# Token halves in X, early residual and sub-keys, and weights by column block in an eight-core encoder layer

## Chip, cores and metric

The kernel runs on all 8 cores of one Trainium2 chip. Each core computes 128 of the 1024 tokens and needs nothing from the others. The metric is the device time of the slowest core in microseconds, as the median of several runs.

## What is computed

One layer over x (1, 1024, 1024) in float32: a mixer of two halves (a gated linear recurrence, and differential attention), W_out, a residual, then a product-key expert layer, and a final norm. Cut to what matters:

```python
n1 = rmsnorm(h, norm_mix_w)
proj = n1 @ w_in                                  # 1024 x 3584: F, Q, I, G, DQ, DK, DV
mixed = concat(hgrn2_group(...), diff_attention_group(...))
h = h + mixed @ w_out
n2 = rmsnorm(h, norm_ffn_w)
qh = n2 @ w_query                                 # 8 heads x 256
s1, s2 = qh[..., :128] @ sub_keys[:, 0].T, qh[..., 128:] @ sub_keys[:, 1].T
# top 16 of each, top 16 of their 256 sums: 16 experts for each token and head
act = gelu(einsum('thkd,td->thk', u[idx], n2))
h = h + einsum('thk,thkd->td', softmax(top_s) * act, v[idx])
out = rmsnorm(h, norm_final_w)
```

u and v have 16384 rows of 1024 floats each.

## The kernel before

Each core lays its own 128 tokens first and those ahead of it behind them, and projects all 1024 tokens, since keys, values and the recurrence need them. The product with w_in is done in three passes of fp32r (high and low parts of both factors: XH, XL, WH, WL), in seven sections of 512 columns (F, Q, I, DQ, DK, G, DV), and each section in eight k-chunks. A chunk of w_in is a DMA of 256 KB into WRAW (`load_w`, line 275); ScalarE casts it to WH (`split`, line 603), and VectorE or GpSimd subtracts to WL (lines 833, 1113). SP issues the load of a chunk as soon as the chunk before it in that place has been split.

The order of the work is written out by hand for each engine, and each engine runs its instructions strictly in order. SP's queue is what the change touches most. After the last load of w_in it does this (lines 293 to 306):

- it waits for DV group 3 (the last that reads the first 512 tokens of X), then loads w_out in two halves of 2 MB each into WO[0] and WO[1], which lie over XH and XL; both raise one semaphore, wo_in;
- it waits for all projections and loads block 0 of w_q (2 MB) into WQ[0], over WL;
- it waits for the last transposition of attention (at_tr) and loads SUB, 1 MB of sub-keys;
- it waits for the product of attention with the values (at_o) and loads XN (own tokens, the residual), ffn_w and fin_w (512 KB each), which all raise x_own_in, and then block 1 of w_q;
- it waits for the whole product with w_out (wo_done) and loads blocks 2 and 3 of w_q.

Between those loads the compute goes as follows. PE runs DV's groups 0 to 3 with the four heads' scores between them (line 485), DV's groups 4 to 7 with the transpositions of the probabilities (line 496), then turns HG (line 509), multiplies probabilities and values (line 517), and multiplies by w_out in two parts of four k-chunks (`project_out`, lines 529, 530, 534). ScalarE takes DV's groups out of PSUM (line 615), copies the turned probabilities to AT (line 708), and casts w_out to WOH in `split_out` (line 718): part 0 after AT of head 1, part 1 after AT of head 3. GpSimd subtracts part 0 to WOL (line 1136), and VectorE part 1 (line 975), before it makes MTL, the low part of the mixed rows (line 970), for which PE waits. VectorE then waits for x_own_in to reach 48 and adds the residual in two halves (line 990). PE turns H (line 547), and runs `queries(h)` (lines 561 and 570), which wait for wq_in[h // 2] and, for head 0, sub_in. VectorE's `picks` finds the experts.

The last stage has 128 slots, 16 for each of 8 heads. For a slot GpSimd issues one indirect DMA (line 1148) that gathers for each of the 128 tokens one row of 8 KB (u and v side by side) into one of eight UV tiles. VectorE takes the dot product with N2 (line 1089), ScalarE makes gelu, coefficient and a diagonal matrix DIAG (lines 764, 767, 770), and PE adds DIAG times the v half into two banks (line 582). The gather of slot n waits for PE's work on slot n - 8 (fma). The first gather waits for wo_done, as UV lies over WO, and for the first eight places of head 0 (`first_picks`, line 1049). Between slots stand the queries and picks of later heads:

```python
steps = [("queries", 0), ("queries", 1), ("picks", 0), ("queries", 2), ("picks", 1)]
for h in range(PEER_HEADS):
    steps += [("slot", h * TOPK + k) for k in range(TOPK // 2)]
    if h + 3 < PEER_HEADS:
        steps.append(("queries", h + 3))
    steps += [("slot", h * TOPK + k) for k in range(TOPK // 2, TOPK)]
    if h + 2 < PEER_HEADS:
        steps.append(("picks", h + 2))
```

## Time and profile before

| | us |
|---|---|
| median of 3 runs, slowest core | 714.85 |
| lowest and highest of the runs | 712.71, 717.31 |
| profiled execution: span of its slowest core (core 7); no other time is given for it | 722.3 |
| profiled execution: spans of all cores | 694.5 to 722.3 |
| PE, VectorE, ScalarE, GpSimd busy (core 7) | 569.9, 376.7, 265.1, 191.0 |
| DMA of core 7 | 170.70 MB, of them 134.23 MB by the gathers' queue (q0) and 36.07 MB by SP's (q1) |

The profile is of one execution, and its page is that of the slowest core. Its engine shares are means over stages that have different limits, so the stages are read one by one: the chain says which wait ended last, the windows say what the DMA moved meanwhile. "Share" in a window or queue row is the mean busy share of the core's 16 DMA engines.

### The profile page before, as it was taken

How to read it: one execution, taken by the hardware profiler on the slowest of the kernel's cores; microseconds unless marked ns; L12 is line 12 of the kernel's file. 1: busy time of each engine (PE TensorE's matmuls, PEld its weight loads, DVE VectorE, ACT ScalarE, POOL GpSimd, SP SyncE). 2: the span in 40 equal slices, each digit the busy share in tenths (PEclk: the TensorE clock that was granted, in tenths of full speed). 3: DMA queues.
4: the chain of work that ended last, by engine and by line, in shares of the span. 5: the costliest groups of instructions: out<-in, count | busy, mean ns of one | idle time of the engine just before them, and what ended most of it. 6: DMA issues, size and time to landing. Idle time of an engine off the chain costs nothing.

```text
span 722.3 us, 6338 instructions; the slowest of 8 cores (694.5 to 722.3 us)
## 1 busy us (share of the span) xinstructions
PE 569.9 (79%) x2060; PEld 361.6 (50%) x2060; DVE 376.7 (52%) x788; ACT 265.1 (37%) x618; POOL 191.0 (26%) x166
## 2 busy tenths in 40 slices
PE   8999999999999998724686849747758586496666
PEld 7878878988866786611432515324224132132222
DVE  3745952456375424752367474374573654844344
ACT  5835224510264362212144332342343343332334
POOL 4103101411040050303142324323333334153330
PEclk9868888888999999969698979989989979799999
DMA  8903401600040759999879999999999999999994
GB/s 228 307 13 102 132 0 45 190 0 1 1 117 1 165 133 285 228 294 348 289 261 334 334 341 346 336 333 332 347 343 334 337 331 350 342 329 347 338 360 201
DMA packets 37377, 170.70 MB, mean 236 GB/s; under 512 B 3936, under 2 KB 4448, under 8 KB 20960
## 3 DMA queue, kind: packets, MB, share of 16 engines
q0 software_dynamic: 18576, 134.23, 53.8%
q1 hardware_dynamic: 18768, 36.07, 18.7%
q8 instruction: 16, 0.26, 0.2%
q14 instruction: 17, 0.14, 0.1%
HBM read 169.76 MB, written 0.52 MB: 236 GB/s over the span
## 4 chain that ended last, share of the span: by engine, by line
DMA 46%; PE 32%; DVE 10%; issue 4%; ACT 4%; SPq 2%; POOL 2%; DVEq 0%; ACTq 0%; POOLq 0%
DMA UV<-uv,IDX 38%; PE PS L582 9%; PE PS L325 9%; PE PS L327 8%; DMA WO<-w_out 3%; DMA fin_w<-norm_fin 2%; DMA XRAW<-x_t 2%; DMA WRAW<-w_in 1%; POOL UV L1148 1%; DVE JUNK L1089 1%; DVE SSQ L807 1%; PE PS L445 1%; DVE WL L833 1%; PE PS L433 1%; PE PS L517 1%
## 5 line engine op out<-in xcount | busy, mean ns | idle before, releaser
L582 PE MATMUL PS<-UV,DIAG 128*128 128x512 f32 x512 | 255.0, 643 | 131.5 <-ACT DIAG L770 131.4
L1089 DVE SCALAR_TENSOR_TENSOR JUNK<-UV,N 128x1024 f32<-128x1024 f32 x128 | 155.4, 1226 | 191.4 <-DMA UV<-uv,IDX 190.1
L582 PEld LDWEIGHTS PS<-UV,DIAG 128*128 128x128 f32 x512 | 97.9, 202 | 284.8 <-ACT DIAG L770 192.6
L1148 POOL DMA_INDIRECT UV<-uv,IDX x127 | 132.3, 1042 | 293.6 <-PE PS L582 256.8
L764 ACT ACTIVATE GELU<-DOT 128x1 f32<-128x1 f32 x128 | 25.9, 202 | 201.4 <-DVE JUNK L1089 201.3
L1113 POOL TENSOR_TENSOR WL<-WRAW,WH 128x512 fp32r<-128x512 f32 x26 | 36.9, 1422 | 135.7 <-ACT WH L603 135.6
L327 PE MATMUL PS<-WH,XH 128*128 128x512 f32 x152 | 64.3, 423 | 2.1 <-DVE WL L833 1.0
L327 PE MATMUL PS<-WL,XH 128*128 128x512 f32 x152 | 62.8, 413 | 0.0
L327 PE MATMUL PS<-WH,XL 128*128 128x512 f32 x152 | 62.7, 413 | 0.0
L770 ACT ACTIVATE DIAG<-consts,COEF 128x128 f32<-128x128 f32 x128 | 51.6, 404 | 4.2
L833 DVE TENSOR_TENSOR WL<-WRAW,WH 128x512 fp32r<-128x512 f32 x30 | 32.2, 1112 | 36.0 <-ACT WH L603 36.0
L325 PE MATMUL PS<-XH,WH 128*128 128x512 f32 x96 | 42.2, 440 | 0.8 <-DVE XL L795 0.8
L325 PE MATMUL PS<-XL,WH 128*128 128x512 f32 x96 | 41.2, 429 | 0.0
L325 PE MATMUL PS<-XH,WL 128*128 128x512 f32 x96 | 41.0, 428 | 0.0
L767 ACT ACTIVATE COEF<-GELU,GW 128x1 f32<-128x1 f32 x128 | 38.0, 297 | 4.2
L603 ACT CAST WH<-WRAW 128x512 fp32r<-128x512 f32 x56 | 33.5, 621 | 14.9 <-DMA WRAW<-w_in 12.2
L327 PEld LDWEIGHTS PS<-WH,XH 128*128 128x128 f32 x152 | 31.0, 204 | 13.5 <-issue 3.8
L327 PEld LDWEIGHTS PS<-WL,XH 128*128 128x128 f32 x152 | 31.0, 204 | 6.4
L327 PEld LDWEIGHTS PS<-WH,XL 128*128 128x128 f32 x152 | 31.1, 204 | 5.6
L561 PEld LDWEIGHTS PS<-HWT,WQ 128*128 128x128 f32 x256 | 30.7, 197 | 3.4 <-issue 3.4
L561 PE MATMUL PS<-HWT,WQ 128*128 128x128 f32 x256 | 30.9, 280 | 0.3 <-DVE HWT L993 0.3
L325 PEld LDWEIGHTS PS<-XH,WH 128*128 128x128 f32 x96 | 20.7, 215 | 5.1 <-DVE XL L795 1.3
(211 smaller groups left out, 593.1 us busy)
## 6 DMA issues: line engine op xcount, KB each, us to landing
WRAW<-w_in SPq DMA_DIRECT2D x56, 256.0 KB, 5.4
WQ<-w_q SPq DMA_DIRECT2D x4, 2048.0 KB, 26.2
XRAW<-x_t SPq DMA_DIRECT2D x16, 256.0 KB, 10.3
WO<-w_out SPq DMA_DIRECT2D x2, 2048.0 KB, 18.0
UV<-uv,IDX POOLq DMA_INDIRECT x127, 18.5
SUB<-sub_t SPq DMA_DIRECT2D x1, 1024.0 KB, 18.4
...
```

The lines of the kernel that those rows point to most:

```text
L325: mm = pe.matmul(bank(group_bank(n)), w[:, h * P:(h + 1) * P], x[:, half(ts)], start=first, stop=last)
L327: mm = pe.matmul(bank(group_bank(n)), x[:, g * P:(g + 1) * P], w, start=first, stop=last)
L561: mm = pe.matmul(tiles(4 + h % 2)[:, a, :], WQ[h // 2][:, k, ms], HWT[:, k, :], start=k == 0, stop=k == KD - 1)
L582: mm = pe.matmul(bank(2 + i), DIAG[n % 4][:, :], UV[n % RING][:, D + i * 512:D + (i + 1) * 512], start=False, stop=n == SLOTS - 1)
L603: act.copy(WH[:, c % KD, :], WRAW[:, c % KD, :]).then_inc(w_hi, 1)
L764: link(act.activation(GELU[:, ns], DOT[:, ns], ACT.Gelu_apprx_tanh))
L767: link(act.activation(COEF[:, ns], GELU[:, ns], ACT.Copy, scale=GW[:, ns]))
L770: act.activation(DIAG[n % 4][:, :], ident, ACT.Copy, scale=COEF[:, ns]).then_inc(diag, 1)
L833: dve.tensor_tensor(WL[:, k, :], WRAW[:, k, :], WH[:, k, :].bitcast(F32), ALU.subtract).then_inc(w_lo["dve"], 1)
L1089: dve.scalar_tensor_tensor(out=JUNK[n % 2][:, :], in0=UV[n % RING][:, 0:D], scalar=1.0, in1=N2[:, :], op0=ALU.mult, op1=ALU.mult, accum_ou ...
L1113: pool.tensor_tensor(WL[:, k, :], WRAW[:, k, :], WH[:, k, :].bitcast(F32), ALU.subtract).then_inc(w_lo["pool"], 1)
L1148: pool.indirect_dma_start(UV[n % RING][:, :], None, uv, bass.IndirectOffsetOnAxis(ap=IDX[:, n:n + 1], axis=0)).then_inc(uv_in[n % RING], 16)
```

## The change

X's high and low parts are laid out with the token half outermost, [P, 2, KD, 512], so that each half is one contiguous 16 KB of a partition. WO and WOL become tiles of one such half and lie over the first halves; WQ[2] and WQ[3] lie over the second halves. XN, ffn_w and the sub-keys (now two tiles, each with its own semaphore) get addresses that are free after the recurrence's last mask and DK's last evacuation, and SP loads them right behind the last load of w_in. All of w_q is issued after the projections, blocks 1 to 3 after at_tr. fin_w is loaded alone, after at_o, with a semaphore of its own that VectorE waits for at the end. The two halves of w_out raise a semaphore each. On the host `columns` stores w_in, w_out and w_q by blocks of 512 columns, in which a partition's eight k-rows lie side by side. UV, Y, YJ, DAJ, MTL, QT and DIAG move to other addresses. What is left out of the diff below are the same matmuls, casts and subtractions with the new indices, and the declarations of the semaphores.

```diff
--- before.py
+++ after.py
@@ -145,7 +145,7 @@
-        XH, XL = at("XH", 16, [P, KD, T], F32R), at("XL", 48, [P, KD, T], F32R)
+        XH, XL = at("XH", 16, [P, 2, KD, 512], F32R), at("XL", 48, [P, 2, KD, 512], F32R)
@@ -170,23 +170,23 @@
-        DAJ = at("DAJ", 188, [P, 512])
+        DAJ = at("DAJ", 192, [P, 512])
...
-        MTH, MTL = at("MTH", 168, [P, KD, P], F32R), at("MTL", 192, [P, KD, P], F32R)
-
-        WO = [at(f"WO{i}", 16 + 32 * i, [P, KD, T]) for i in range(2)]
-        WOL = [at(f"WOL{i}", 16 + 32 * i, [P, KD, T], F32R) for i in range(2)]
+        MTH, MTL = at("MTH", 168, [P, KD, P], F32R), at("MTL", 188, [P, KD, P], F32R)
+
+        WO = [at(f"WO{i}", 16 + 32 * i, [P, KD, 512]) for i in range(2)]
+        WOL = [at(f"WOL{i}", 16 + 32 * i, [P, KD, 512], F32R) for i in range(2)]
...
-        XN, ffn_w, fin_w = (at(n, 144 + 4 * i, [P, D]) for i, n in enumerate(("XN", "ffn_w", "fin_w")))
+        XN, ffn_w, fin_w = (at(n, kb, [P, D]) for kb, n in ((196, "XN"), (200, "ffn_w"), (144, "fin_w")))
...
-        WQ = [at(f"WQ{i}", kb, [P, KD, 512]) for i, kb in enumerate((96, 172, 112, 80))]
-        SUB = at("SUB", 8, [P, 16, P])
-        QT = [at(f"QT{i}", 4 + i, [P, 2, P]) for i in range(2)]
-        DIAG = [at(f"DIAG{i}", 6 + i / 2, [P, P]) for i in range(4)]
+        WQ = [at(f"WQ{i}", kb, [P, KD, 512]) for i, kb in enumerate((96, 172, 32, 64))]
+        SUB = [at(f"SUB{i}", kb, [P, 8, P]) for i, kb in enumerate((12, 4))]
+        QT = [at(f"QT{i}", 8 + i, [P, 2, P]) for i in range(2)]
+        DIAG = [at(f"DIAG{i}", 10 + i / 2, [P, P]) for i in range(4)]
@@ -200,15 +200,16 @@
-        UV = [at(f"UV{i}", 16 + 8 * i, [P, 2 * D]) for i in range(RING)]
-        Y, YJ = at("Y", 80, [P, D]), at("YJ", 84, [P, D])
+        UV = [at(f"UV{i}", kb, [P, 2 * D]) for i, kb in enumerate((16, 24, 48, 56, 80, 88, 112, 120))]
+        Y, YJ = at("Y", 96, [P, D]), at("YJ", 100, [P, D])
@@ -272,7 +273,7 @@
-                sp.dma_start(WRAW[:, k, :], w_in[:, k, s * 512:(s + 1) * 512]).then_inc(w_raw_in[k], 16)
+                sp.dma_start(WRAW[:, k, :], w_in[:, s, k, :]).then_inc(w_raw_in[k], 16)
@@ -290,20 +291,23 @@
                 wait_all(sp, low_parts(c - KD))
                 load_w(c)
 
+            sp.wait_ge(hg_mask, HEADS)
+            for dst, src in ((XN, x_n), (ffn_w, norm_ffn)):
+                sp.dma_start(dst[:, :], src).then_inc(x_own_in, 16)
+            sp.dma_start(SUB[1][:, :, :], sub_t[:, 1, :, :]).then_inc(sub_in[1], 16)
+            who, count = evacuated(GROUP[DK_, 7])
+            sp.wait_ge(out_of[who], count)
+            sp.dma_start(SUB[0][:, :, :], sub_t[:, 0, :, :]).then_inc(sub_in[0], 16)
             sp.wait_ge(proj_done, GROUP[DV_, 3] + 1)
             for i in range(2):
-                sp.dma_start(WO[i][:, :, 0:512], w_out[:, :, half(i)]).then_inc(wo_in, 16)
+                sp.dma_start(WO[i][:, :, :], w_out[:, i, :, :]).then_inc(wo_in[i], 16)
             sp.wait_ge(proj_done, len(GROUPS))
-            sp.dma_start(WQ[0][:, :, :], w_q[:, :, 0:512]).then_inc(wq_in[0], 16)
-            sp.wait_ge(at_tr, HEADS)
-            sp.dma_start(SUB[:, :, :], sub_t).then_inc(sub_in, 16)
+            for i in (0, 1, 2, 3):
+                if i == 1:
+                    sp.wait_ge(at_tr, HEADS)
+                sp.dma_start(WQ[i][:, :, :], w_q[:, i, :, :]).then_inc(wq_in[i], 16)
             sp.wait_ge(at_o, 1)
-            for dst, src in ((XN, x_n), (ffn_w, norm_ffn), (fin_w, norm_fin)):
-                sp.dma_start(dst[:, :], src).then_inc(x_own_in, 16)
-            for i in range(1, 4):
-                if i == 2:
-                    sp.wait_ge(wo_done, 2)
-                sp.dma_start(WQ[i][:, :, :], w_q[:, :, i * 512:(i + 1) * 512]).then_inc(wq_in[i], 16)
+            sp.dma_start(fin_w[:, :], norm_fin).then_inc(fin_in, 16)
@@ -561,13 +566,13 @@
-                if h == 0:
-                    pe.wait_ge(sub_in, 16)
+                if h % 4 == 0:
+                    pe.wait_ge(sub_in[h // 4], 16)
...
-                    mm = pe.matmul(tiles(6 + h % 2)[:, a, :], QT[h % 2][:, a, :], SUB[:, 2 * h + a, :], start=True, stop=True)
+                    mm = pe.matmul(tiles(6 + h % 2)[:, a, :], QT[h % 2][:, a, :], SUB[h // 4][:, 2 * (h % 4) + a, :], start=True, stop=True)
@@ -710,12 +715,13 @@
                 if part == 0:
-                    act.wait_ge(wo_in, 32)
                     wait_all(act, low_parts(7 * KD - 1))
                 else:
                     act.wait_ge(proj_done, len(GROUPS))
                 for i in range(2):
-                    act.copy(WOH[part][:, :, half(i)], WO[i][:, 4 * part:4 * part + 4, 0:512]).then_inc(wo_hi, 1)
+                    if part == 0:
+                        act.wait_ge(wo_in[i], 16)
+                    act.copy(WOH[part][:, :, half(i)], WO[i][:, 4 * part:4 * part + 4, :]).then_inc(wo_hi, 1)
@@ -984,7 +990,7 @@
-            dve.wait_ge(x_own_in, 48)
+            dve.wait_ge(x_own_in, 32)
@@ -1094,6 +1100,7 @@
+            dve.wait_ge(fin_in, 16)
             dve.wait_ge(y_sq, 1)
@@ -1165,6 +1172,10 @@
+    def columns(a):
+
+        return np.ascontiguousarray(rows(a).reshape(P, KD, -1, 512).transpose(0, 2, 1, 3))
+
@@ -1178,8 +1189,8 @@
-        "w_in": rows(w_in[0]), "w_out": rows(w_out[0]), "w_q": rows(peer_w_query[0]),
-        "sub_t": np.ascontiguousarray(np.asarray(peer_sub_keys)[0].reshape(16, KEYS, P).transpose(2, 0, 1)),
+        "w_in": columns(w_in[0]), "w_out": columns(w_out[0]), "w_q": columns(peer_w_query[0]),
+        "sub_t": np.ascontiguousarray(np.asarray(peer_sub_keys)[0].reshape(16, KEYS, P).transpose(2, 0, 1).reshape(P, 2, 8, KEYS)),
```

## Rows read from the trace of the kernel before

**Rows 1.** The page of core 7: its span line, and the chain by engine and by line.
```profile
span 722.3 us, 6338 instructions; the slowest of 8 cores (694.5 to 722.3 us)
...
DMA 46%; PE 32%; DVE 10%; issue 4%; ACT 4%; SPq 2%; POOL 2%; DVEq 0%; ACTq 0%; POOLq 0%
DMA UV<-uv,IDX 38%; PE PS L582 9%; PE PS L325 9%; PE PS L327 8%; DMA WO<-w_out 3%; DMA fin_w<-norm_fin 2%; DMA XRAW<-x_t 2%; DMA WRAW<-w_in 1%; POOL UV L1148 1%; DVE JUNK L1089 1%; DVE SSQ L807 1%; PE PS L445 1%; DVE WL L833 1%; PE PS L433 1%; PE PS L517 1%
```

**Rows 2.** Span and mean granted TensorE clock of three of the eight cores.
```profile
core 0: 695.9 us, clock 0.940
...
core 6: 709.8 us, clock 0.898
core 7: 722.3 us, clock 0.899
```

**Rows 3.** The chain of core 7 in order of time: start us, us, what.
```profile
274.24 11.18 DMA fin_w<-norm_fin
...
287.72 3.82 PE PS L561 x32
...
297.89 1.11 POOL UV L1148
```

**Rows 4.** The timeline of core 7 from 250 to 286 us, from W_out's casts on.
```profile
257.54 3.72 ACT L718 CAST WOH<-WO 128x2048 fp32r<-128x2048 f32 x2 [6.35 <-DMA WO<-w_out]
...
259.53 9.10 POOL L1136 TENSOR_TENSOR WOL<-WO,WOH 128x2048 fp32r<-128x2048 f32 x2 [45.92 <-ACT WOH L718]
...
272.90 0.68 DVE L970 TENSOR_TENSOR MTL<-PS,MTH 128x512 fp32r<-128x512 f32 x1
...
273.63 1.19 PE L534 MATMUL PS<-WOH,MTL 128*128 128x512 f32 x4 [0.72 <-DVE MTL L970]
...
283.38 1.07 PE L534 MATMUL PS<-WOH,MTL 128*128 128x512 f32 x4
285.44 1.29 DVE L990 TENSOR_TENSOR H<-PS,XN 128x512 f32<-128x512 f32 x2 [6.09 <-DMA fin_w<-norm_fin]
```

**Rows 5.** W_in's last load in the chain; WO's readers and its two loads.
```profile
204.26 4.63 DMA WRAW<-w_in
...
L975 DVE TENSOR_TENSOR WOL<-WO,WOH x2: 2279/3231/4183, 266.6 to 270.7; 128x2048 fp32r<-128x2048 f32 x2
...
DMA to landing us min/median/max: 14.6/18.0/21.4
```

**Rows 6.** Windows of core 7; behind the engines: clock, DMA share, GB/s.
```profile
258.00:264.00 6.00, 5.72 (x33) 4.63 (x32) 0.00 (x0) 5.78 (x6) 4.47 (x1) 1.00 0.01 1
264.00:298.00 34.00, 29.57 (x202) 25.86 (x201) 17.29 (x39) 11.22 (x22) 4.74 (x3) 1.00 0.95 235
...
355.00:370.00 15.00, 13.02 (x54) 8.35 (x53) 7.23 (x11) 5.72 (x20) 4.28 (x4) 0.91 0.56 174
...
711.00:722.30 11.30, 5.64 (x12) 2.07 (x12) 4.13 (x8) 5.70 (x14) 0.00 (x0) 0.88 0.19 72
```

**Rows 7.** Packets, MB, share: cores 7, 6 (298:356), its gathers, core 7 400:600, 299:306.
```profile
q1 hardware_dynamic: 1516, 3.04, 22.5%
...
q1 hardware_dynamic: 505, 1.00, 6.4%
...
L1148 POOL DMA_INDIRECT UV<-uv,IDX x127: 932/937/1960, 298.5 to 677.5; - x127
...
q0 software_dynamic: 9280, 67.57, 99.1%
...
q1 hardware_dynamic: 624, 1.26, 72.0%
q0 software_dynamic: 84, 0.67, 27.8%
```

**Rows 8.** One slot's matmuls on core 7 at either level of the clock.
```profile
329.77 1.98 PE L582 MATMUL PS<-UV,DIAG 128*128 128x512 f32 x4 [1.24 <-ACT DIAG L770]
...
345.57 3.78 PE L582 MATMUL PS<-UV,DIAG 128*128 128x512 f32 x4 [4.76 <-ACT DIAG L770]
```

More of the change, by code:

```diff
@@ L313, in _, with passes @@
         def _(pe):
-            def passes(k):
-                return ((WH[:, k, :], XH[:, k, :]), (WH[:, k, :], XL[:, k, :]), (WL[:, k, :], XH[:, k, :]))
+            def passes():
+                return (WH, XH), (WH, XL), (WL, XH)
             def product(n, k):
                 s, g = GROUPS[n]
-                for j, (w, x) in enumerate(passes(k)):
+                for j, (w, x) in enumerate(passes()):
                     first, last = k == 0 and j == 0, k == KD - 1 and j == 2
@@ L324, in product @@
                         h, ts = feature_tile(s, g)
-                        mm = pe.matmul(bank(group_bank(n)), w[:, h * P:(h + 1) * P], x[:, half(ts)], start=first, stop=last)
+                        mm = pe.matmul(bank(group_bank(n)), w[:, k, h * P:(h + 1) * P], x[:, ts, k, :], start=first, stop=last)
                     else:
-                        mm = pe.matmul(bank(group_bank(n)), x[:, g * P:(g + 1) * P], w, start=first, stop=last)
+                        mm = pe.matmul(bank(group_bank(n)), x[:, g // 4, k, g % 4 * P:(g % 4 + 1) * P], w[:, k, :], start=first,
+                                       stop=last)
                 return mm
@@ L367, in _ @@
             for k in range(KD):
-                for j, (w, x) in enumerate(passes(k)):
+                for j, (w, x) in enumerate(passes()):
                     if j == 0:
@@ L376, in _ @@
                     for n in range(FIRST):
-                        mm = pe.matmul(bank(group_bank(n)), w[:, n * P:(n + 1) * P], x[:, half(0)],
+                        mm = pe.matmul(bank(group_bank(n)), w[:, k, n * P:(n + 1) * P], x[:, 0, k, :],
                                        start=k == 0 and j == 0, stop=k == KD - 1 and j == 2)
@@ L529, in project_out @@
                         pe.matmul(bank(i), MTH[:, k, :], WOH[part][:, j, half(i)], start=k == 0, stop=False)
-                        pe.matmul(bank(i), MTH[:, k, :], WOL[i][:, k, 0:512], start=False, stop=False)
+                        pe.matmul(bank(i), MTH[:, k, :], WOL[i][:, k, :], start=False, stop=False)
                     pe.wait_ge(mt_lo, part + 1)
@@ L794, in low_tokens @@
                 dve.wait_ge(xh, i * KD + k + 1)
-                dve.scalar_tensor_tensor(out=XL[:, k, half(i)], in0=XRAW[:, k, half(i)], scalar=mix_w[:, k:k + 1],
-                                         in1=XH[:, k, half(i)].bitcast(F32), op0=ALU.mult, op1=ALU.subtract).then_inc(xl, 1)
+                dve.scalar_tensor_tensor(out=XL[:, i, k, :], in0=XRAW[:, k, half(i)], scalar=mix_w[:, k:k + 1],
+                                         in1=XH[:, i, k, :].bitcast(F32), op0=ALU.mult, op1=ALU.subtract).then_inc(xl, 1)
             for k in range(KD):
@@ L974, in _ @@
                 dve.wait_ge(wo_hi, 2 + i + 1)
-                dve.tensor_tensor(WOL[i][:, 4:8, 0:512], WO[i][:, 4:8, 0:512], WOH[1][:, :, half(i)].bitcast(F32),
+                dve.tensor_tensor(WOL[i][:, 4:8, :], WO[i][:, 4:8, :], WOH[1][:, :, half(i)].bitcast(F32),
                                   ALU.subtract).then_inc(wo_lo[1], 1)
@@ L1135, in _ @@
                 pool.wait_ge(wo_hi, i + 1)
-                pool.tensor_tensor(WOL[i][:, 0:4, 0:512], WO[i][:, 0:4, 0:512], WOH[0][:, :, half(i)].bitcast(F32), ALU.subtract
+                pool.tensor_tensor(WOL[i][:, 0:4, :], WO[i][:, 0:4, :], WOH[0][:, :, half(i)].bitcast(F32), ALU.subtract
                                    ).then_inc(wo_lo[0], 1)
```

11 lines of the change are left out of this document (6 added, 5 removed).

## Prediction

> **What bounds the kernel now.** I read the spans of the cores first, then the shares of the chain, then the chain in order of time between the last projection and the first gather, then windows and queue bytes of the DMA. The chain [rows 1] gives 46% of the span to DMA and 38% to the gathers of UV alone: the last 57% of the execution is 128 gathers of 1.05 MB through a ring of eight. Spans differ a lot between cores [rows 2]: cores 6 and 7 had a lower mean granted clock (0.898 and 0.899, the others 0.93 to 0.94) and end last, at 709.8 and 722.3 us. So the time is theirs. What the reader is to see in the rest is a budget for core 7: first gather issued at 297.9 [rows 3], 134.23 MB of rows at a steady 67.57 MB in 200 us, 338 GB/s [rows 7], and 11.3 us from the end of the bulk of the transfers to the end of the span [rows 6].
>
> That budget can be checked. Between 298 and 356 us the load queue of core 7 (q1) still moved 3.04 MB of W_q beside the gathers [rows 7]. 297.9 + (134.23 + 3.04)/0.338 + 11.3 = 297.9 + 406.1 + 11.3 = 715.3. The span is 722.3, so 7.0 us are missing; they are the dip of rows 6: from 355 to 370 us the engines were busy 0.56 and moved 174 GB/s, 15 x (1 - 174/338) = 7.3 us lost. Core 6 with 1.00 MB left over and first gather at 298.5 [rows 7]: 298.5 + 135.23/0.338 + 11.3 = 709.9 against 709.8 measured, with no dip. So the stage is bound by transfers, and three things set its end: when it starts, what other bytes stand in it, and whether the ring ever runs dry.
>
> **Early loads (residual XN, ffn_w, both halves of SUB).** Removed: the wait of H. In the chain the load of fin_w takes 11.18 us to 285.42 [rows 3], and VectorE was idle 6.09 us for it before the first H [rows 4], although W_out's product was done at 284.45 (the last row of PE there) and its half 0 some 2.7 us sooner. After the change fin_w is no longer in that wait. Added: four issues on SP (0.3 to 0.5 us each) behind the last W_in load, which is issued by about 205 [rows 5], with two waits (hg_mask, DK group 7) that are over by then: all DK groups are evacuated before the DV products, which need the last W_in load. Behind them on SP's queue stand only W_out's loads, which wait for a matmul at 235 anyway: cost 0 there. The DMA moves these 2.1 MB in 6 us while it is nearly idle. What can be hurt is the last W_in load, in the chain with 4.63 us at 204.26 [rows 5]: nothing lost if loads of one queue are served in order, up to 2.1/0.338 = 6.2 us if they all go ahead of it. W_out's two loads, issued 0.65 us apart, landed after 14.6 and 21.4 us [rows 5], that is one after the other; I take 0.
>
> **W_out: two semaphores, contiguous blocks.** Its issue does not move: the old tile already used only the half that is free after DV group 3. The first cast needed both halves: ScalarE was idle 6.35 us until 257.54 [rows 4]. Now it starts with half 0 (issued at 235.4, landed 14.6 later) at 251.2 (257.54 - 6.35), where ScalarE's idle time began, and the second cast starts at 257.5 at the latest. PE itself hardly waits there: it is busy with DV groups 6 and 7 until 262.8, so the value matrix product starts 0.3 us earlier only. The gain is one step on. GpSimd's two subtractions ran from 259.5 to 268.6 and VectorE's from 266.6 to 273.0 beside them, 4.18 us for the first and 2.28 for the second [rows 5]; MTL came at 272.90 and PE waited for it until 273.63 [rows 4]. With GpSimd done by 264.1 and VectorE at 2.28 each from 265.8, MTL comes at 270.4, before PE asks at 272.4: 1.1 us more. W_out's product then ends at 283.05 in place of 284.45.
>
> **Sum up to the first gather.** H's second half is added at 283.1 to 283.8, before at 286.04 to 286.73; PE starts the queries at about 284.7, before at 287.72 [rows 3]. All behind is unchanged, so the first gather is issued at 295.0: 2.9 us gained (no less than 1.4, the chain's part, even if H had no wait; 4 at the most if W_out's loads land much sooner). W_q's block 0 is needed at 284.7 and is issued at 262.0 as before, and the first 2 MB of W_out took 14.6 us [rows 5]: even three more would do.
>
> **W_q: blocks 1 to 3 behind block 0 at once.** Before, block 1 waited for the value product (271), blocks 2 and 3 for wo_done (284.5). Now all four, 8.4 MB, and fin_w's 0.5 MB stand in the queue from 263. Before, the loads moved at 235 GB/s from 264 to 298, at a busy share of 0.95 [rows 6]. At that rate 8.9 MB from 264 to 295 leave 8.9 - 31 x 0.235 = 1.6 MB for the gather stage in place of 3.04. How fast blocks of 16 KB per partition go is not in the trace. Bounds: 235 GB/s as now, or 338 as the 8 KB rows of the gathers. From 299 to 306 us q1 moved 1.26 MB in a share of 72% (250 GB/s of its own time) and q0 0.67 MB in 27.8% (344) [rows 7], which says that packets of 2 KB cost more per byte. SUB, contiguous like the new blocks, was moved in whole 8 KB pieces, so the new ones will be larger too. I take 300 GB/s: 8.9 MB end at 293.7, nothing is left, but then the DMA idles until the first gather's bytes at 297.0 (2.0 us from issue to bytes, as the first of W_q's bytes: issued at 262.0, and next to nothing moved up to 264 [rows 6]). At 235 the 1.6 MB cost 4.7 - 2.0 = 2.7 us more.
>
> The Trainium skill speaks against the faster blocks (DMA: Bandwidth & Descriptors, "Why small descriptors are slow"): the engine pays about 3 cycles for a packet over its 32-byte beats, which for 2 KB is 3 in 67. An estimate from it: 235 would become 246 GB/s, and 1.3 MB would be left. The rows at 250 against 344 show more than that, though beside other traffic. I keep it as a rival below, with its time worked out from rows.
>
> **The dip.** On core 7 the gathers of slots 0 to 7 landed late beside W_q (slot 6 reached PE at 345.57 [rows 8], 48 us after the first gather); the next seven came in a burst while PE and ScalarE were in queries(3), and the ring was refilled too late. Without the 3 MB the first eight are down by 297 + 8 x 3.1 = 322 and the refill starts with slot 0. VectorE ends picks(1) near 311.5 (314.4 less 2.9), so slot 0 is done by PE at about 319 and the ring is refilled 3 us before it is empty. Bounds 0 (core 6) and 7 us; I take 2.
>
> **UV's, Y's and the small tiles' new addresses, w_in by column block.** A W_in load still takes 128 pieces of 2 KB, 112 KB apart: 0, at most the spread of the present ones. UV waits for wo_done as before: 0. The wait of VectorE on fin_w before Y is over 400 us early: 0.
>
> **Sum.** Core 7: 295.0 + 2.0 + 134.23/0.338 (397.1) + 2 + 11.3 = 707.4, against 722.3: -14.9. Core 6: 298.5 - 2.9 + 2.0 + 397.1 + 11.3 = 706.0, against 709.8: -3.8. The profiled execution shows only its span, 722.3, which is 7.5 us over the median of 714.85; so in the ordinary run the last core had not all of core 7's dip and leftover. I take the middle of the two gains, 9.4, and put the median at 705.5 us (-1.3%).
>
> **Rivals.** (a) The blocks load no faster, 235 to 246 GB/s, and 1.3 to 1.6 MB stay in the gather stage: 2.7 us more, 708.2. For it: the engines were busy 0.95 while 235 GB/s moved [rows 6], so it may be the memory's pace with several cores loading and not the packets'. Against: 250 and 344. Chance 0.25. (b) Full gain: loads gone, no dip anywhere, and the ordinary run is like core 7's: 714.85 - 16.9 = 698. Against: core 6 had no dip to lose. Chance 0.14. (c) Nothing: the gain up to the first gather is given back because the last W_in loads share the DMA with 2.1 MB of early loads: -9.4 + 6.2 = 711.5. Chance 0.10. (d) Slower: TensorE at 1.2 GHz. A slot takes PE 1.98 us at the full clock and 3.78 at the half one [rows 8]; a gather takes the DMA 3.1. With all eight slots waiting for PE at its restart, the granted clock decides: under 0.64 (1.98/3.1) PE becomes the bound of the ring and each slot costs up to 0.68 us more. Over 32 slots that is 22 us, and 705.5 + 22 = 727 us. Before, the clock was half after the gaps and rose within two or three slots. Chance 0.05. My forecast has 0.46.
>
> **Numbers.** Predicted 705.5 us; the range goes from rival (b) less its 2 us of uncertainty to (c): 696 to 712. About 1% (7.1 us) is what a measurement of this kernel can tell from no change. Faster by over 1% means under 707.7: the forecast for most of its chance (0.38), half of (a) (0.12) and (b) (0.14): 0.64. Within 1%: 0.30. Slower: 0.06.
>
> **What would show it.** Right: no wait of H for a load, H's first half about 2.7 us before its second; ScalarE's first W_out cast without a DMA wait; GpSimd's W_out subtractions over before VectorE's begin, these at 2.3 us each; q1 with fewer than 1 MB after the first gather; no 15 us window under 300 GB/s among the slots. Wrong: W_in's last loads longer than 4.6 us, a gather rate below 338, a granted clock under 0.64 for tens of us after the first slot, or cores 6 and 7 with another clock in the projections, which moves the time by more than the change.

## The result and the profile after

The changed kernel took 704.06 us (median of 12 runs, 700.61 to 712.12), the kernel before 713.8 us (median of 12, 709.96 to 717.31): ratio 0.986, 95% interval 0.9838 to 0.9881, 9.7 us faster. On the chip of the f and g kernels below most executions had one die (cores 0 to 3 or 4 to 7) at a lower clock and took some 15 us more, so there I give executions without that as "clean", and for profiles the mean span of the cores of dies without it. The profiled execution took 703.37 us, its slowest core, core 6, 701.4. Spans, and with them the mean granted clock of cores 6 and 7, first, after the change (before: [rows 2]):

```profile
core: us from the first to the last instruction, mean granted TensorE clock
core 0: 687.7 us, clock 0.945
...
core 6: 701.4 us, clock 0.926
core 7: 696.6 us, clock 0.924
```

The chain that ended last, on the page after (before: [rows 1]). DMA went from 46% of the span to 37% and fin_w from 2% to nothing. But the chain is followed through one of two engines that wait for each other in the ring, so 9% of it is not 9% of time.

```profile
span 701.4 us, 6340 instructions; the slowest of 8 cores (687.7 to 701.4 us)
...
PE 44%; DMA 37%; DVE 12%; issue 3%; ACT 3%; POOL 1%; SPq 0%; DVEq 0%; ACTq 0%; POOLq 0%
```

The loads of w_out and the readers of its tiles on core 6 after the change: duration in ns (least, median, most), then start of the first and the last in us. The last line is the time from issue to landing of the two loads. GpSimd starts its second half at 247.9 and is done at 252.5, before VectorE begins at 256.0, so that both of VectorE's take 2.28; before, the first took 4.18 beside GpSimd [rows 5].

```profile
L724 ACT CAST WOH<-WO x4: 1902/1906/1911, 241.3 to 255.8; 128x2048 fp32r<-128x2048 f32 x4
L303 SPq DMA_DIRECT2D WO<-w_out x2: 327/380/434, 225.6 to 226.0; - x2
L1143 POOL TENSOR_TENSOR WOL<-WO,WOH x2: 4585/4600/4615, 243.3 to 247.9; 128x2048 fp32r<-128x2048 f32 x2
L981 DVE TENSOR_TENSOR WOL<-WO,WOH x2: 2284/2288/2291, 256.0 to 258.2; 128x2048 fp32r<-128x2048 f32 x2
...
DMA to landing us min/median/max: 10.2/12.6/15.0
```

Its timeline a little later (start, duration; in brackets idle time ahead and what ended it). H's two halves are added 3.1 us apart, each behind PE's product and neither behind a load; before, both waited for fin_w [rows 4]. MTL at 260.44 is ready before PE asks for it at 262.77.

```profile
260.44 0.68 DVE L976 TENSOR_TENSOR MTL<-PS,MTH 128x512 fp32r<-128x512 f32 x1
...
262.77 1.22 PE L539 MATMUL PS<-WOH,MTL 128*128 128x512 f32 x4
...
271.89 0.69 DVE L996 TENSOR_TENSOR H<-PS,XN 128x512 f32<-128x512 f32 x1 [2.88 <-PE PS L539]
...
274.97 0.69 DVE L996 TENSOR_TENSOR H<-PS,XN 128x512 f32<-128x512 f32 x1 [2.39 <-PE PS L539]
```

Windows of core 6: the 30 us before the first gather (issued at 286.6), the first and second 20 us of the gather stage, and its steady part. The columns are as in [rows 6]. The last figure is GB/s.

```profile
256.60:286.60 30.00, 27.93 (x175) 24.60 (x174) 14.83 (x39) 7.95 (x20) 0.02 (x1) 0.91 0.81 271
286.60:306.60 20.00, 8.17 (x38) 5.19 (x37) 18.92 (x72) 5.81 (x15) 7.72 (x8) 0.73 0.85 253
306.60:326.60 20.00, 19.00 (x66) 10.13 (x65) 8.89 (x16) 5.95 (x20) 8.19 (x8) 0.93 0.98 334
...
366.60:666.60 300.00, 208.99 (x532) 90.65 (x531) 157.13 (x374) 103.15 (x316) 103.95 (x97) 0.93 0.99 336
```

And the gathers' queue in the 80 us from the first gather on (packets, MB, share). q1, the queue of the loads, has no row there: nothing of W_q is left, where [rows 7] had 3.04 and 1.00 MB.

```profile
q0 software_dynamic: 3450, 25.18, 95.3%
```

So the budget of the kernel has two terms that became shorter, and I took both on all eight cores: from W_out's issue to the first gather, 61.6 us before and 60.0 after (59.0 on cores 0 to 3; 61.0 on cores 4 to 7, where the granted clock of core 6 fell to 0.83 in the ten us from 265.6 on), and from there to the end 418.5 before and 414.2 after. The third is W_out's issue itself: 215.7 to 225.6 us after, and before 215.7 to 220.5 on six cores but 234.5 and 235.4 on cores 6 and 7. There the granted clock was 0.81 for over 100 us of the projections, as this window of core 7 before has it (core 7 after: 0.96).

```profile
70.00:120.00 50.00, 49.63 (x198) 41.04 (x198) 28.05 (x47) 13.93 (x22) 4.62 (x3) 0.81 0.21 61
```

This comes with either kernel: in the profiles of f1 and g2 below, cores 4 to 7 have 0.81 in the same stretch too, with W_out's issue at 233 to 238 us. So the 21 us between the two profiled spans are no measure of the change.

On the six other cores of before the clock was not lowered, and compared with them the third term moved the wrong way. From the end of SP's last issue of a W_in load to the issue of W_out it took 29.6 us before in their mean, and 31.3 after in the mean of all eight. The 2.1 MB of early loads are issued right behind that W_in load and moved beside it. On core 6 after the change the chain has 6.37 us for it, where [rows 5] has 4.63:

```profile
191.19 6.37 DMA WRAW<-w_in
...
192.10 0.42 SPq L296 DMA_DIRECT2D XN<-x_n  x1
```

### The profile page after: what moved, and what is told of

It reads as the page before. It is cut to its first block, busy times and chain, and to the rows that moved or that the text cites. A ratio compares the mean times of both kernels' runs of the same rounds, so it can differ in the third digit from the quotient of the medians.

```text
span 701.4 us, 6340 instructions; the slowest of 8 cores (687.7 to 701.4 us)
## 1 busy us (share of the span) xinstructions
PE 557.6 (79%) x2060; PEld 349.8 (50%) x2060; DVE 378.9 (54%) x788; ACT 263.4 (38%) x618; POOL 193.8 (28%) x166
## 4 chain that ended last, share of the span: by engine, by line
PE 44%; DMA 37%; DVE 12%; issue 3%; ACT 3%; POOL 1%; SPq 0%; DVEq 0%; ACTq 0%; POOLq 0%
DMA UV<-uv,IDX 35%; PE PS L587 11%; PE PS L331 11%; PE PS L329 9%; PE PS L382 4%; DVE WL L839 2%; DVE JUNK L1095 1%; PE PS L490 1%; PE PS L450 1%; PE PS L522 1%; PE PS L438 1%; DMA XRAW<-x_t 1%; DMA WRAW<-w_in 1%; ACT DIAG L776 1%; DVE PROD L872 1%
## 5 line engine op out<-in xcount | busy, mean ns | idle before, releaser
L1155 POOL DMA_INDIRECT UV<-uv,IDX x127 | 134.2, 1057 | 285.0 <-PE PS L587 241.4
L331 PE MATMUL PS<-WH,XH 128*128 128x512 f32 x152 | 61.8, 407 | 5.9 <-DVE WL L839 3.4
L331 PE MATMUL PS<-WL,XH 128*128 128x512 f32 x152 | 60.4, 397 | 0.0
L331 PE MATMUL PS<-WH,XL 128*128 128x512 f32 x152 | 60.2, 396 | 0.0
L329 PE MATMUL PS<-XH,WH 128*128 128x512 f32 x96 | 38.9, 406 | 0.0
L329 PE MATMUL PS<-XH,WL 128*128 128x512 f32 x96 | 38.0, 396 | 0.0
L329 PE MATMUL PS<-XL,WH 128*128 128x512 f32 x96 | 38.0, 396 | 0.0
L331 PEld LDWEIGHTS PS<-WH,XH 128*128 128x128 f32 x152 | 29.1, 191 | 17.8 <-issue 7.6
L331 PEld LDWEIGHTS PS<-WH,XL 128*128 128x128 f32 x152 | 29.2, 192 | 5.4
L566 PEld LDWEIGHTS PS<-HWT,WQ 128*128 128x128 f32 x256 | 29.6, 192 | 2.6 <-issue 2.6
L801 DVE SCALAR_TENSOR_TENSOR XL<-XRAW,mix_w,XH 128x512 fp32r<-128x512 f32 x16 | 16.9, 1082 | 12.7 <-ACT XH L639 11.6
## 6 DMA issues: line engine op xcount, KB each, us to landing
WRAW<-w_in SPq DMA_DIRECT2D x56, 256.0 KB, 5.6
XRAW<-x_t SPq DMA_DIRECT2D x16, 256.0 KB, 10.0
WO<-w_out SPq DMA_DIRECT2D x2, 2048.0 KB, 12.6
```

The costliest lines, as they stand in the source:

```text
L329: mm = pe.matmul(bank(group_bank(n)), w[:, k, h * P:(h + 1) * P], x[:, ts, k, :], start=first, stop=last)
L331: mm = pe.matmul(bank(group_bank(n)), x[:, g // 4, k, g % 4 * P:(g % 4 + 1) * P], w[:, k, :], start=first, stop=last)
L566: mm = pe.matmul(tiles(4 + h % 2)[:, a, :], WQ[h // 2][:, k, ms], HWT[:, k, :], start=k == 0, stop=k == KD - 1)
L1155: pool.indirect_dma_start(UV[n % RING][:, :], None, uv, bass.IndirectOffsetOnAxis(ap=IDX[:, n:n + 1], axis=0)).then_inc(uv_in[n % RING], 16)
```

## The experiments

My theory was the prediction's: three edits of order (residual and sub-keys early, W_q at once, W_out's halves apart) each bring their part, and the storage by block helps the loads. The rival that grew out of the two terms above: the storage alone does it, and the order is along for the ride. Twelve kernels, in three sets; each set ran on one chip. The chips differ in the steady gather rate (335 GB/s with the change and the e kernels, 338 on the chip of f and g, as in the trace of before), so the stage is compared only within a chip.

In the table, "to gather" is W_out's issue to the first gather, "stage" from there to the end, "left" the MB that other loads moved in the stage's first 80 us, "first 20" the GB/s of its first 20 us: each a mean over eight cores of the profiled execution. "Cores" is the mean span of clean cores over all executions; of before it was 700.3 in the set of f and 701.2 in that of g. The 61.2 of f4 comes from two cores with a clock of 0.81 ahead of the first gather (67.6); the other six have 59.0.

| kernel | chip | to gather | stage | left | first 20 | cores |
|---|---|---|---|---|---|---|
| before | its own trace | 61.6 | 418.5 | 1.9 | 289 | |
| before | f, g | | | | | 700.3, 701.2 |
| before | e | | | | | 705.4 |
| changed | first | 60.0 | 414.2 | 0 | 282 | 696.5 |
| e1_strided | e | 59.0 | 417.5 | 1.2 | 301 | 698.4 |
| e2_wq_late | e | 59.0 | 414.4 | 0.5 | 297 | 695.3 |
| e3_both_late | e | 59.0 | 414.6 | 0.7 | 310 | 695.6 |
| e4_slots_first | e | 59.1 | 414.4 | 0 | 280 | 694.4 |
| f1_before_blocks | f, g | 59.0 | 411.8 | 1.0 | 325 | 690.9 |
| f2_win_rows | f, g | 59.0 | 410.5 | 0 | 292 | 691.3 |
| f3_pad | f, g | 59.0 | 411.3 | 0 | 288 | 689.8 |
| f4_extra | f, g | 61.2 | 421.3 | 4.1 | 315 | 700.1 |
| g1_blocks_again | f, g | 59.0 | 411.5 | 0.9 | 326 | 689.3 |
| g2_changed_again | f, g | 59.0 | 411.3 | 0 | 282 | 690.3 |
| g3_strided_wq_late | f, g | 59.1 | 416.8 | 1.7 | 289 | 695.0 |
| g4_best | f, g | 59.0 | 410.6 | 0.4 | 303 | 690.4 |

**W_out and W_q stored by rows again, all else as changed.**

```diff
-                sp.dma_start(WO[i][:, :, :], w_out[:, i, :, :]).then_inc(wo_in[i], 16)
+                sp.dma_start(WO[i][:, :, :], w_out[:, :, half(i)]).then_inc(wo_in[i], 16)
-                sp.dma_start(WQ[i][:, :, :], w_q[:, i, :, :]).then_inc(wq_in[i], 16)
+                sp.dma_start(WQ[i][:, :, :], w_q[:, :, i * 512:(i + 1) * 512]).then_inc(wq_in[i], 16)
```

> The changed kernel with w_out and w_q stored and read as before (2 KB pieces, 4 and 8 KB apart), all else as changed. Theory (the contiguous blocks made the loads fast enough to be over before the first gather): the last of W_q lands after the first gather is issued, q1 has 0.5 to 2 MB in the gather stage, W_out's second half lands after some 16 to 21 us in place of 12 to 16, and the kernel is 1 to 4 us slower than the changed one (705 to 708). Rival (rate set by the memory, not by the pieces): landing times and bytes as in the changed kernel, no difference.

Measured: 709.03 us (7 runs, 706.15 to 734.0), before 712.54 on the same chip, ratio 0.993 (0.9902 to 0.9959). The bytes left and the landings were as expected, the time 1 us over. Of the gain in the mean span (10 to 11 us with blocks, from 705.4 to 694.4 and 695.3) 7.0 remain. This is what it costs on core 5. The landing of W_q's four loads:

```profile
DMA to landing us min/median/max: 15.9/24.7/56.2
```

And the busy share of its DMA engines in tenths, and their GB/s, in 40 slices of 2 us from the first gather on (281.5), with the bytes of its queues:

```profile
DMA  7999999999899899944899998999717998999999
GB/s 213 247 341 298 314 358 347 327 357 344 307 332 345 274 373 345 336 165 129 305 332 328 299 274 332 356 373 332 254 57 197 381 348 291 356 295 274 324 373 344
...
q0 software_dynamic: 3123, 22.83, 83.9%
q1 hardware_dynamic: 620, 1.47, 7.6%
```

One block of W_q needed 56.2 us to land, and the transfers dip twice: 165 and 129, then 254, 57 and 197. Against 338 that is 2 us x (0.51 + 0.62 + 0.25 + 0.83 + 0.42) = 5.3 us. With 1.47/0.335 = 4.4 us for the bytes it makes 9.7; this core's stage is 422.6 (704.1 less 281.5) against 414.4 with blocks, 8.2 more. The dip of [rows 6] is back with a strided W_q in the stage, though W_q was issued at once.

In the dips the DMA engines are idle (4 and 4 tenths busy, then 7, 1 and 7), so it is the ring that has run dry. At the second one GpSimd waits from 332.12 to 339.91 for PE, which had gone into queries(3) before its next slots:

```profile
330.74 3.73 PE L566 MATMUL PS<-HWT,WQ 128*128 128x128 f32 x32
...
331.18 0.94 POOL L1155 DMA_INDIRECT UV<-uv,IDX  x1 [1.53 <-PE PS L587]
339.91 1.40 POOL L1155 DMA_INDIRECT UV<-uv,IDX  x1 [7.79 <-PE PS L587]
```

That is the mechanism that the prediction gave for core 7 before. It can be counted on all cores: of the 60 us that begin 20 us behind the first gather, the engines were idle 3.4 us before, 2.3 in e1, 1.1 in g3 below, and 0.5 to 0.6 with every kernel that has blocks.

**Blocks, but W_q 1 to 3 as late as before; then also the residual late.**

```diff
-            for i in (0, 1, 2, 3):
-                if i == 1:
-                    sp.wait_ge(at_tr, HEADS)
-                sp.dma_start(WQ[i][:, :, :], w_q[:, i, :, :]).then_inc(wq_in[i], 16)
+            sp.dma_start(WQ[0][:, :, :], w_q[:, 0, :, :]).then_inc(wq_in[0], 16)
...
+            for i in (1, 2, 3):
+                if i == 2:
+                    sp.wait_ge(wo_done, 2)
+                sp.dma_start(WQ[i][:, :, :], w_q[:, i, :, :]).then_inc(wq_in[i], 16)
```

> The changed kernel with blocks 1 to 3 of w_q issued as before: block 1 after the value product, blocks 2 and 3 after the whole product with w_out. Theory (bytes in the gather stage cost their time at 338 GB/s): 2 to 3 MB of q1 in the gather stage, 6 to 9 us more in it, less the DMA idle time that the changed kernel has now before and during its first gathers (3 to 6 us): 2 to 5 us slower than changed, 706 to 709. Rival (the transfers of W_q fill time in which the ring waits anyway): no difference, 703 to 705.

Measured: 701.94 us (5 runs, 700.13 to 703.07), ratio 0.9841 (0.9815 to 0.9868). The second kernel takes this and moves XN and ffn_w back too:

```diff
-            for dst, src in ((XN, x_n), (ffn_w, norm_ffn)):
-                sp.dma_start(dst[:, :], src).then_inc(x_own_in, 16)
...
-            sp.dma_start(fin_w[:, :], norm_fin).then_inc(fin_in, 16)
+            for dst, src in ((XN, x_n), (ffn_w, norm_ffn), (fin_w, norm_fin)):
+                sp.dma_start(dst[:, :], src).then_inc(x_own_in, 16)
...
-            dve.wait_ge(x_own_in, 32)
+            dve.wait_ge(x_own_in, 48)
```

> As the kernel with late W_q, and in addition XN, ffn_w and fin_w loaded together after the value product, with the wait of the residual on all three, as before; sub-keys stay early. Theory: the residual waits for fin_w again by 0 to 4 us on each core, and 1 MB more stands in the queue: 3 to 5 us slower than the kernel with late W_q, about 710 to 713. Rival (the wait of the residual is hidden because the gather stage is bound by the sum of bytes): 1.0 MB more at 338 GB/s, 3 us slower whatever the residual waits.

Measured: 702.26 us (5 runs, 700.44 to 715.87), ratio 0.9849 (0.982 to 0.9878). Both expectations missed: they had some 2 to 5 and then 3 to 5 us more, and neither kernel loses anything, with 0.5 and 0.7 MB left in the stage. In the second H waits for no load on any core, though fin_w is in its wait again: the queue ahead of it now empties in time. With blocks, both edits of order are worth nothing.

**The first picks behind the first slots.** With every gather down early, I looked for a new dip: picks(1) stands between the first gathers and slot 0, and the first refill of the ring waits for slot 0.

```diff
-            steps = [("queries", 0), ("queries", 1), ("picks", 0), ("queries", 2), ("picks", 1)]
+            steps = [("queries", 0), ("queries", 1), ("picks", 0), ("queries", 2)]
...
+                if h == 0:
+                    steps.insert(len(steps) - TOPK // 2 + 3, ("picks", 1))
```

> The changed kernel with slots 0 to 2 put ahead of picks(1) in the order that all engines follow. In the changed kernel the DMA share falls to 0.84 to 0.91 between 20 and 40 us after the first gather, since slot 0 waits on VectorE for picks(1), which ends 17 us after the first gather, and the ring is refilled late. Theory (that dip is the new loss): it goes, the stage from first gather to end is 2 to 5 us shorter than 414 us, 699 to 702. Rival (the dip is made up by faster transfers later, or it is the half clock of TensorE at its restart): less than 1 us.

Measured: 701.04 us (5 runs, 699.06 to 701.88), ratio 0.9836 (0.981 to 0.9862). GpSimd on core 6: the ninth gather, the first refill, is issued 13.11 us after the first.

```profile
279.07 1.11 POOL L1157 DMA_INDIRECT UV<-uv,IDX  x1 [32.18 <-DVE IDX L1057]
...
292.18 0.93 POOL L1157 DMA_INDIRECT UV<-uv,IDX  x1 [3.01 <-PE PS L589]
```

In the changed kernel that distance is 23.67:

```profile
286.58 1.11 POOL L1155 DMA_INDIRECT UV<-uv,IDX  x1 [34.10 <-DVE IDX L1055]
...
310.25 0.93 POOL L1155 DMA_INDIRECT UV<-uv,IDX  x1 [13.79 <-PE PS L587]
```

Ten us earlier, and the stage is 414.4 against 414.2. The expectation had misplaced the low DMA share: 0.84 to 0.91 is that of the first 20 us, and from 20 to 40 us it is 0.98 to 1.00. The ring did not need the earlier refill: the eight gathers of the ring last some 25 us from their first bytes, so it had not run dry at 310.25 either. The theory of a new dip falls, and of the prediction's last 2 us of dip nothing is left to find.

**The kernel before, with W_out and W_q stored by block and nothing else.** The tiles, waits and order stay.

```diff
-                sp.dma_start(WO[i][:, :, 0:512], w_out[:, :, half(i)]).then_inc(wo_in, 16)
+                sp.dma_start(WO[i][:, :, 0:512], w_out[:, i, :, :]).then_inc(wo_in, 16)
...
-                sp.dma_start(WQ[i][:, :, :], w_q[:, :, i * 512:(i + 1) * 512]).then_inc(wq_in[i], 16)
+                sp.dma_start(WQ[i][:, :, :], w_q[:, i, :, :]).then_inc(wq_in[i], 16)
```

> The kernel before, with one thing changed: w_out and w_q are stored by column block, so that a load of 2 MB reads 16 KB in a row per partition. All issues, waits and addresses on the core as before. New theory (the storage of w_out and w_q carries nearly all of the gain, as the kernel with strided pieces lost half of it and late loads lost none): first gather 59 us after W_out's issue on every core, no core waiting for fin_w for long, 702 to 705. Rival (the order of the loads and the storage each carry a part): 707 to 710, with waits of H for fin_w left.

Measured: 710.78 us (7 runs, 708.59 to 726.47) against 722.88 for before (11 runs). The mean span of its clean cores is 690.9, before 700.3. Its own time is above the 702 to 705 that were expected, but none of its executions was clean on both dies. That called for a second time, beside the changed kernel itself:

> The kernel before with w_out and w_q stored by column block and nothing else changed, measured again beside the changed kernel. Theory (storage carries nearly all of the gain): ratio to before 0.983 to 0.989, within 0.3% of the changed kernel; 59 us from W_out's issue to the first gather, stage within 1.5 us of the changed kernel's. Rival (the order of loads carries a third or more): at least 3 us slower than the changed kernel.

> The changed kernel itself, in the same call as the others. All theories: ratio to before 0.984 to 0.988.

Measured: 707.75 us (6 runs), 711.13 (8) and before 719.54 (10); clean executions 693.74 and 694.20 with blocks alone, 696.05 with the whole change, 709.45 to 711.75 (three) before. Mean spans 689.3, 690.3 and 701.2. The storage alone gives the whole gain; what the rest of the change adds to it is nothing, at most 0.3% the wrong way, on few executions. The sign at least has a source: from SP's last W_in issue to W_out's it takes 29.8 us here, where the kernel before has 29.6, and 31.0 to 32.2 in the kernels with early loads (means of the cores whose clock was not lowered). These are windows of core 6 of blocks alone, the 30 us before the first gather at 279.7 and the 20 after it:

```profile
249.70:279.70 30.00, 27.93 (x192) 24.86 (x191) 15.34 (x39) 9.87 (x21) 0.00 (x0) 1.00 0.98 333
279.70:299.70 20.00, 7.55 (x39) 4.83 (x38) 18.92 (x72) 5.83 (x15) 7.74 (x8) 0.67 0.98 322
```

The same two of core 0 of the changed kernel on that chip:

```profile
250.40:280.40 30.00, 27.93 (x192) 24.87 (x191) 15.37 (x39) 9.89 (x21) 0.00 (x0) 1.00 0.83 292
280.40:300.40 20.00, 6.48 (x38) 4.65 (x38) 18.92 (x72) 5.81 (x15) 7.75 (x8) 0.77 0.85 254
```

And what the loads left behind in the stage's first 80 us with blocks alone:

```profile
q0 software_dynamic: 3562, 26.02, 95.2%
q1 hardware_dynamic: 74, 0.95, 3.4%
```

Here is why W_q at once buys nothing. With it the engines are busy 0.85 of the 20 us after the first gather is issued, while the ring fills; without it 0.98, since the last 0.95 MB of W_q go through that gap. 0.95 MB is 2.8 us at 338 GB/s, and 20 x (0.98 - 0.85) is 2.6 us. In the mean of the cores the first 20 us run at 326 and 282 GB/s, which is 0.88 MB for the 0.9 left. The stages last 411.5 and 411.3.

**W_in stored by rows, W_out and W_q by block.**

```diff
-                sp.dma_start(WRAW[:, k, :], w_in[:, s, k, :]).then_inc(w_raw_in[k], 16)
+                sp.dma_start(WRAW[:, k, :], w_in[:, k, s * 512:(s + 1) * 512]).then_inc(w_raw_in[k], 16)
```

> The changed kernel with w_in alone stored by rows as before (the same 2 KB pieces 112 KB apart per partition, at other offsets). Theory (w_in's new place does nothing): the same as the changed kernel, 702 to 705, and W_out's issue at the same 217 to 226 us. Rival (it carries a part of the gain, in the 56 loads of the projections): W_out's issue 1 to 4 us later, 705 to 708.

Measured: clean executions 697.42, 697.51 and 698.22 against 696.05 with W_in by block, mean spans 691.3 and 690.3. The median is 709.81 (7 runs), the ratio 0.9644 with an interval of 0.9343 to 0.9945 that says only faster than before. W_in's layout makes no difference that can be told.

**Blocks of 2 KB pieces.** A block of 16 KB per partition differs from the old source in two ways: it is one piece, and its addresses are close together. Here each 2 KB row of a block is followed by 256 empty bytes, so that a load takes 2 KB pieces again, 2304 bytes apart.

```diff
-                sp.dma_start(WQ[i][:, :, :], w_q[:, i, :, :]).then_inc(wq_in[i], 16)
+                sp.dma_start(WQ[i][:, :, :], w_q[:, i, :, 0:512]).then_inc(wq_in[i], 16)
...
+        return np.ascontiguousarray(np.pad(columns(a), ((0, 0), (0, 0), (0, 0), (0, 64))))
```

> The changed kernel with w_out and w_q by column block, but each 2 KB row followed by 256 bytes that are not read: the same compact place in memory, in pieces of 2 KB. Theory A (the size of the pieces is what made the loads fast): landing times as with strided pieces, W_out's first half 10 to 16 us, the stage some 417 us, 705 to 709. Theory B (it is the spread of the pieces over a pitch that is a power of two, 4 and 8 KB, with all partitions 32 or 64 KB apart): landing as with whole blocks, 7.2 to 10 us, and 701 to 705.

Measured: mean span 689.8, stage 411.3, both as with whole blocks (690.3, 411.3); median 712.1 (8 runs). The landing of W_q's loads on core 0:

```profile
DMA to landing us min/median/max: 7.9/16.8/23.0
```

The quickest load took 7.9 us with 2 KB pieces, 7.1 whole (f1) and 9.1 in the old layout (g3), the least of any core; W_out's quicker load, in the mean of the cores, 9.3, 8.3 (f2) and 12.6 us (g3). The DMA view of core 0 says that they were moved in pieces:

```profile
DMA packets 37521, 170.70 MB, mean 249 GB/s; under 512 B 3952, under 2 KB 4464, under 8 KB 21232
```

On the page of the changed kernel the same line reads:

```profile
DMA packets 32145, 170.70 MB, mean 243 GB/s; under 512 B 3952, under 2 KB 4464, under 8 KB 15088
```

So 6144 packets of 2 KB, 1024 for each of the six loads, stand for 768 larger ones (5376 more in all), and a block takes 0.8 us more at its quickest. What makes the old loads slow is mostly where the pieces lie, and not their size alone. In the old layout the pieces of a partition are 4 KB (W_out) and 8 KB (W_q) apart. The partitions are 32 and 64 KB apart, but so they are with whole blocks, which are fast; that distance by itself is not the cause. The padding changed it as well, to 36 and 72 KB. So it stays open whether the distance between the pieces slows the loads, or small pieces together with partitions 32 or 64 KB apart.

**4.2 MB more in the gather stage.** The computation is unchanged; W_q's block 0 is loaded twice more once its queries are done.

```diff
+            sp.wait_ge(q_done, 2)
+            for i in range(2):
+                sp.dma_start(WQ[0][:, :, :], w_q[:, 0, :, :]).then_inc(extra_in[i], 16)
+                sp.wait_ge(extra_in[i], 16)
```

> The changed kernel with 4.2 MB more of loads in the gather stage: block 0 of w_q is read again twice into its own place, one load after the other, once the second head's queries are done; nothing waits for them but the last step. Theory (bytes in the gather stage cost their time at 338 GB/s): stage 12 us longer, 426 us, less up to 3 us that go into the dip after the first gathers: 713 to 716. Rival (the ring is not bound by bytes but by its round trip): under 5 us, 704 to 709.

Measured: 721.54 us (6 runs). Core 0, the 80 us from the first gather on:

```profile
q0 software_dynamic: 3107, 22.70, 84.4%
q1 hardware_dynamic: 273, 3.95, 13.6%
```

The stage is 421.3 us against 411.3, and the mean span 700.1 against 690.3: 10.0 and 9.8 us for 4.19 MB, where 338 GB/s make 12.4. The 2.4 us that are missing fit the idle share at the ring's start again: its first 20 us run at 315 GB/s in place of 282. With the first 1 MB taken as free, the rest costs 10.0/3.2 = 3.1 us per MB, near the 1/0.338 = 3.0 of the gather rate. (On cores 4 to 7, whose clock was not lowered in the stage, it is 420.0 and 2.7 us per MB; cores 0 and 1 had 0.78 there.)

**Strided storage with W_q late; blocks with W_q late and the slots first.** The first of these (g3) is e2 with the two sources stored by rows as in e1; the second (g4) is e2 with the picks moved as in e4.

> The changed kernel with w_out and w_q stored by rows and blocks 1 to 3 of w_q issued late, both as before: what is left of the change is the token halves, the early residual and sub-keys, and fin_w on its own. Theory (the early residual frees H of its wait, 2.5 us in the mean of the cores, and 2.1 MB leave the busy time, but only while loads are slow): ratio to before 0.990 to 0.995, 59 us from W_out's issue to the first gather. Rival (nothing without the blocks): 0.997 to 1.003. Rival (early W_q was what gave the strided kernel its half of the gain): 1.000, with 3 MB left in the stage.

Measured: 717.24 us (7 runs), clean executions 704.36 and 706.02, before 709.45. Its mean span is 695.0, so it keeps 6.2 us of the 10.9 that the changed kernel gains on before's 701.2. Its stage is 416.8 with 1.7 MB left, 5.5 more than with blocks: 1.7 MB less the free 1 MB makes some 2 us, and 0.6 are dip. The rest, some 3 us, goes with slower transfers: in the first 20 us the engines are as busy as in g1 (0.98), but move 289 GB/s in place of 326. The early residual and W_out's two semaphores are in this kernel beside the old storage, and H waits for no load: 59.1 us from W_out's issue to the first gather against 61.6 is what they are worth together without blocks, less the 2 us that the early loads cost ahead of W_out.

> The changed kernel with w_q's blocks 1 to 3 issued late and slots 0 to 2 ahead of picks(1). Theory (both only fill the same few us of idle DMA around the first gathers): ratio 0.982 to 0.985, at most 0.3% under the changed kernel. Rival (they add up): 0.980 or less.

Measured: mean span 690.4, changed 690.3; median 711.59 (8 runs). Nothing more is to be had from the order.

## Why the prediction was right, and where it was not

The time, 704.06, is within the range and 1.4 us from the number. The steps, in the order of the prediction:

- The first gather. H's wait for fin_w is gone on all cores, W_out's casts no longer wait for the second half, GpSimd is done before VectorE starts, and MTL comes in time. From W_out's issue to the first gather it took 59.0 us where the clock was full; the prediction has 59.6 for core 7 (62.5 less 2.9). But the cause was mis-named: blocks in the old order have 59.0 as well (f1, g1, where H still waits 2.9 us for fin_w on one core and loses nothing by it), and so has the old storage with early loads (e1, g3). Early residual with W_out's semaphores on one side and quick loads on the other are substitutes here; the prediction booked the first two as a gain by their own right, which holds only with strided storage.
- W_q's bytes. Nothing of q1 was left, as forecast. 300 GB/s for a block was a choice between 235 and 338; a first block of 2 MB in 7.2 us is 290, and core 6 of blocks alone moved 333 in the 30 us before its first gather. Rival (a), blocks no faster, is out. The 1.9 MB that went were priced by their bytes, less 2.0 us of idle DMA at the stage's start. f4 and g1 bear out both halves of that: bytes cost about 3 us per MB, above a first 1 MB that is nearly free.
- The reason for (a) fell too, and with it my counter. I read 250 against 344 GB/s [rows 7] as "packets of 2 KB cost more per byte". f3 says that this is the smaller part: 2 KB pieces close together take 0.8 to 1 us more than whole blocks, the old layout 4 (W_out's quicker load in the mean of the cores: 8.3, 9.3, 12.6). What I had not weighed was the addresses. By the Trainium skill (DMA: Bandwidth & Descriptors, "Why small descriptors are slow (HBM only)") 3 cycles in 67 would be an estimated 0.35 us of 7.9; f3 shows 0.8 over whole blocks, over twice the estimate. The Trainium skill (DMA: Bandwidth & Descriptors, "Latency and other measured facts") also has copies of [128 partitions x 16 KiB] at 207 GB/s when the rows of the partitions lie 512 KiB apart, at 164 and 103 with 2 and 4 MiB, and back at 214 with 4 MiB padded by 4 KiB; the partitions here were 32 and 64 KB apart, so no run here bears on it.
- The dip. Its place, the refill of the ring behind queries(3), was right (e1), and the 15 us windows after the change stay above 300 GB/s behind the first 20 us. The prediction kept 2 us for it, and the engines are idle 0.5 us where it would lie. It comes with strided W_q in the stage (e1, with W_q issued at once, dips twice on core 5), not with 0.95 MB of blocks (g1). I took 2.0 us as idle at the ring's start; it was 2.3 to 2.5 of the first 20 us, which ran at 248 to 329 GB/s with no W_q in them, and that is where the early W_q's gain is lost.
- W_in's last load. The prediction took 0 for the early loads beside it, and this step missed: some 2 us in the mean of the cores (29.6 us before and 29.8 in g1 against 31.3 after, 31.0 in g2 and 32.2 in f2), with 6.37 us in the chain for a load that had 4.63. Rival (c) occurred with a third of its 6.2 us (its sum is 705.5 + 6.2 = 711.7, not 711.5). That the number held all the same is in part luck. W_in's layout is worth 0, as taken (f2). Rival (d), TensorE at half clock behind the ring, did not occur: PE was granted 0.73 in the first 20 us behind core 6's first gather, 0.93 in the next 20 and 0.93 over the 300 us from 366.6 on.
- "So the time is theirs" (cores 6 and 7) was wrong as a step. Their late end came for the most part from a granted clock of 0.81 in the projections of that execution: after the change, with a clock of 0.96 there (70 to 120 us), core 6 issued W_out 9 us sooner, though the early loads stand ahead of it. The stage's prediction for core 7, 297.1 + 397.1 and so on, makes 412.4 from the first gather; measured at 338 GB/s, 411.3 (g2).
- Taking the middle of two cores' gains, 9.4 us, met 9.7 by luck: nothing in the trace said that the ordinary run lay midway, and core 7 had a dip and leftover bytes well above the mean of the cores. On the mean over cores the same two terms give 61.6 - 59.0 = 2.6 and 418.5 - 411.3 = 7.2. Of the 7.2, 1.9 MB at 338 GB/s are 5.6, less 1.7 that are now idle at the ring's start, and 2.8 were dip: 6.7. With 2 us lost ahead of W_out the terms leave about 8 us, from one execution before; the mean spans in the set of g say 10.9. This difference is open.

## What to carry to other kernels

When a load is slow, first ask where its pieces lie in memory: a source repacked so that each load is compact gave the whole gain here (9.4 and 11.9 us in the mean span, in two sets), without touching one wait, and it made the reordering of the loads superfluous. Which of the two sources, w_out's or w_q's, brings how much of it was not tried. Price bytes that spill into a transfer-bound stage at its rate, but only from the point where they no longer fit into the gap in which its ring fills. Loads moved into a quiet stretch are not free either if the last load that is waited for is still under way: look at that load's time after the change. And test an edit that seems to bring a gain without the others: edits that remove the same lateness add up to one.

## What had not been expected

- The quickest load of W_out or W_q on a core, 2 MB, took 9.1 to 16.8 us in the old layout and 7.1 to 11.2 by block, from core to core; with 2 KB pieces at 2304 bytes it took 7.9 to 12.8. For W_out the addresses cost a good third (9.3 to 12.6 us in the mean), the piece size about a tenth (8.3 to 9.3).
- Strided loads hurt the gathers beside them by more than their bytes, in two ways: at the same busy share of 0.98 all transfers together ran at 289 GB/s in place of 326 (g3, g1), and the ring later ran dry, down to 57 GB/s in 2 us (e1).
- Two chips held different steady gather rates with the same kernel, 335 and 338 GB/s, which is 3.5 us over this stage.
- The granted clock of cores 4 to 7, or of cores 6 and 7 alone, stood at 0.81 for over 100 us of projections in some executions and was 0.96 to 1.00 in others of the same kernel, and this moved W_out's issue by 15 to 20 us.
- 2.1 MB of loads behind the last W_in load, meant to be free, delayed W_out by some 2 us.
